# Small loads moved to later pairs, and the second weight unit put behind the whole first one, at the entry of a four-block network

### Which function is being tuned?

```python
def rms_norm(x, gain):
    xf = x.astype(jnp.float32)
    xf = xf * lax.rsqrt(jnp.mean(xf * xf, axis=-1, keepdims=True) + RMS_EPS)
    return (xf * gain.astype(jnp.float32)).astype(x.dtype)

def swiglu(x, w_gate, w_up, w_down):
    return (jax.nn.silu(x @ w_gate) * (x @ w_up)) @ w_down
...
    for l in range(DEPTH):
        x = x + 0.5 * swiglu(rms_norm(x, norm_ffn1[l]), ffn1_w_gate[l], ffn1_w_up[l], ffn1_w_down[l])
        x = x + hybrid_mixer(rms_norm(x, norm_mix[l]), w_in[l], w_proj_dil[l], w_proj_sb[l],
                             w_out[l], cos, sin)
        x = x + 0.5 * swiglu(rms_norm(x, norm_ffn2[l]), ffn2_w_gate[l], ffn2_w_up[l], ffn2_w_down[l])
```

### What does the change do?

The 20 parameter loads go out three at a time behind each unit load of pairs 2 to 4; the table goes out in four column parts, one behind the down unit of each of the pairs 6 to 9, and its two readers wait for four arrivals. At the first entry `FIRST_LAG` becomes 8, so TensorE takes all eight chunks of the first unit and then all eight of the second; the matmul that spreads the row scales (`first_rstd`) comes behind the second unit's fifth chunk. ScalarE and VectorE make the input halves 5, 6 and 7 ahead of splitting the second unit.

```diff
-FIRST_LAG = 4
+FIRST_LAG = KC
+PAR_FROM, PAR_EACH = 2, 3
+C1_AT_PAIR = (6, 7, 8, 9)
...
+            def small(p, n):
+
+                at = (3 * (p - PAR_FROM) + n) * PAR_EACH
+                for dst, src in par_loads[at:at + PAR_EACH] if p >= PAR_FROM else ():
+                    sp.dma_start(dst, src).then_inc(par_in, 16)
...
+                first = (l, s0) == (0, 0) and uses is uses1
                 for p in range(1, PAIRS):
                     load(2, UNIT, uses(l, s0) + p - 1, cols(w_gate, l, p * UC))
-                    if (l, s0, p) == (0, 0, 1) and uses is uses1:
-                        for dst, src in par_loads:
-                            sp.dma_start(dst, src).then_inc(par_in, 16)
-                        sp.dma_start(consts[:, 0:C1_N], c1_in).then_inc(c1_in_s, 16)
+                    if first:
+                        small(p, 0)
                     load(0, UNIT, uses(l, s0) + p, cols(w_up, l, up0 + p * UC))
+                    if first:
+                        small(p, 1)
                     load(1, UNIT, uses(l, s0) + p, rows(w_down, l, (p - 1) * UC, UC // P))
+                    if first:
+                        small(p, 2)
+                        if p in C1_AT_PAIR:
+                            part = C1_AT_PAIR.index(p)
+                            x = slice(C1_N * part // len(C1_AT_PAIR), C1_N * (part + 1) // len(C1_AT_PAIR))
+                            sp.dma_start(consts[:, x], c1_in[:, x]).then_inc(c1_in_s, 16)
...
-                after()
+                if not first:
+                    after()
                 for k in range(KC - lag, KC):
                     chunk(1, k)
+                    if first and k == KC // 2:
+                        after()
...
                 high(4)
-                split_hi(1, 0)
                 high(5)
                 high(6)
                 high(7)
+                split_hi(1, 0)
...
                 low(4)
-                split_lo(1, 0)
                 low(5)
                 low(6)
                 low(7)
+                split_lo(1, 0)
```

More of the change, by code:

```diff
@@ L1043, in mixer1 @@
                 plain_start([(slot(i), u(i)) for i in range(2)], 3 * l + 1)
-                pe.wait_ge(c1_in_s, 16)
+                pe.wait_ge(c1_in_s, 16 * len(C1_AT_PAIR))
                 for i in range(2, M1_PROJ):
@@ L2201, in masked @@
                         dve.tensor_tensor(d, s, m, ALU.mult).then_inc(sb_step, 1)
-                dve.wait_ge(c1_in_s, 16)
+                dve.wait_ge(c1_in_s, 16 * len(C1_AT_PAIR))
                 for i in range(M1_PROJ):
```

### What does the profiler show before the change?

One profiled execution on the slowest core, in us unless ns is written; L12 is line 12 of the kernel. 1 busy time (PEld: TensorE's weight loads), 2 busy tenths in 40 slices (PEclk: granted clock), 3 DMA queues, 4 the chain that ended last, 5 costly groups with the idle time before them and its releaser, 6 DMA issues.

```text
span 2099.3 us, 39834 instructions
## 1 busy us (share of the span) xinstructions
PE 2074.1 (99%) x17419; PEld 2000.6 (95%) x17419; DVE 1481.5 (71%) x1748; ACT 1109.0 (53%) x1360; POOL 134.7 (6%) x126
## 2 busy tenths in 40 slices
PE   8999999999999999999999999999999999999998
PEld 8999999999999999999999999999999989999998
DVE  5556866655655586675557998768777899767776
ACT  5444364534544446453444576756555375756555
POOL 0001000100100000010000000001001000001100
PEclk9999999999999999999999999999999999999999
DMA  8555544566565664366655544446664554445652
GB/s 266 186 183 179 187 143 139 187 198 200 166 216 182 201 190 160 101 199 223 223 181 161 173 140 147 153 161 202 207 198 141 170 181 154 133 151 177 201 200 101
DMA packets 287631, 370.62 MB, mean 177 GB/s; under 512 B 10674, under 2 KB 259682, under 8 KB 287330
## 3 DMA queue, kind: packets, MB, share of 16 engines
q1 hardware_dynamic: 281426, 361.47, 53.2%
q10 hardware_dynamic: 6032, 6.61, 1.0%
HBM read 365.43 MB, written 1.05 MB: 175 GB/s over the span
## 4 chain that ended last, share of the span: by engine, by line
PE 80%; DVE 14%; ACT 3%; issue 1%; DMA 1%; ACTq 0%; SPq 0%; DVEq 0%; POOL 0%
PE ps L648 24%; PE ps L650 23%; PE ps L649 23%; DVE wlo L1980 5%; DVE sq L2622 3%; ACT whi L1372 1%; PE ps L808 1%; PE ps L806 1%; PE ps L804 1%; PE ps L708 1%; PE ps L963 1%; ACTq L1589 0%; PE ps L1149 0%; PE ps L990 0%; PE ps L1182 0%
## 5 line engine op out<-in xcount | busy, mean ns | idle before, releaser
L648 PE MATMUL ps<-hhi,whi 128*128 128x256 f32 x3774 | 1060.9, 281 | 9.7 <-DVE hlo L1986 3.1
L1980 DVE TENSOR_TENSOR wlo<-raw,whi 128x2048 fp32r<-128x2048 f32 (+1 forms) x345 | 781.1, 2264 | 386.2 <-ACT whi L1372 386.1
L649 PE MATMUL ps<-hlo,whi 128*128 128x256 f32 x3774 | 1046.5, 277 | 0.0
L650 PE MATMUL ps<-hhi,wlo 128*128 128x256 f32 x3774 | 1046.5, 277 | 0.0
L1372 ACT ACTIVATE whi<-raw 128x2048 fp32r<-128x2048 f32 (+1 forms) x347 | 653.1, 1886 | 634.4 <-PE ps L650 515.5
L648 PEld LDWEIGHTS ps<-hhi,whi 128*128 128x128 f32 x3774 | 708.7, 188 | 21.8 <-issue 6.3
L649 PEld LDWEIGHTS ps<-hlo,whi 128*128 128x128 f32 x3774 | 709.5, 188 | 2.2 <-issue 1.4
L650 PEld LDWEIGHTS ps<-hhi,wlo 128*128 128x128 f32 x3774 | 708.8, 188 | 0.3
L648 PE MATMUL ps<-hidhi,whi 128*128 128x256 f32 x880 | 243.7, 277 | 0.3 <-DVE hidlo L2401 0.3
L649 PE MATMUL ps<-hidlo,whi 128*128 128x256 f32 x880 | 243.5, 277 | 0.0
L650 PE MATMUL ps<-hidhi,wlo 128*128 128x256 f32 x880 | 243.4, 277 | 0.0
(11 more groups left out here) (318 smaller groups left out, 2173.9 us busy)
## 6 DMA issues: line engine op xcount, KB each, us to landing
raw<-in_ffn_w_up SPq DMA_DIRECT2D x88, 1024.0 KB, 5.3
raw<-in_w_in SPq DMA_DIRECT2D x68, 1024.0 KB, 5.2
raw<-in_ffn_w_down SPq DMA_DIRECT2D x66, 1024.0 KB, 4.9
raw<-in_ffn_w_gate SPq DMA_DIRECT2D x43, 1024.0 KB, 5.4
raw<-in_w_gate SPq DMA_DIRECT2D x32, 1024.0 KB, 5.4
raw<-in_w_branch SPq DMA_DIRECT2D x16, 1024.0 KB, 4.9
raw<-in_nsa_cmp_w SPq DMA_DIRECT2D x8, 1024.0 KB, 5.4
raw<-in_w_out SPq DMA_DIRECT2D x6, 1024.0 KB, 4.9
```

The costliest lines, as they stand in the source:

```text
L648: pe.matmul(o, w_hi, m_hi, start=start, stop=False, skip_group_check=True)
L649: pe.matmul(o, w_hi, m_lo, start=False, stop=False, skip_group_check=True)
L650: return pe.matmul(o, w_lo, m_hi, start=False, stop=stop, skip_group_check=True)
L1980: dve.tensor_tensor(wlo[:, slot, 0:n], raw[:, slot, 0:n], whi[:, slot, 0:n].bitcast(F32), ALU.subtract) \
```

### How fast was the old version?

| | |
|---|---|
| time, median of 3 runs | 2106.9 us (2104.59 to 2109.13) |
| profiled execution | 2101.07 us, span 2099.3 us |
| TensorE matmul busy | 2074.1 us (99%) |
| TensorE weight load busy | 2000.6 us (95%) |
| VectorE, ScalarE, GpSimd busy | 1481.5, 1109.0, 134.7 us |
| DMA | 370.62 MB, mean 177 GB/s |
| TensorE busy in the first 200 us | 193.27 us |
| granted clock from 10 to 15 us, from 15 to 20 us | 0.69, 1.00 of full speed |

### What was expected?

TensorE was taken as the bound (2074.1 of 2099.3 us busy), so only its early waits could be regained: 1.1 + 1.2 + 1.5 - 0.3 = 3.5 us, or 0.17%, giving 2103.4 us, range 2099.5 to 2107.5 us.

### What happened to the run time?

About level: a run takes 0.29% less time than it did.

| | before | changed |
|---|---|---|
| time, median of 22 runs | 2104.27 us (2097.41 to 2111.76) | 2099.2 us (2091.96 to 2103.45) |
| ratio | | 0.9971, 95% interval 0.9960 to 0.9982 |
| profiled execution, span | 2099.3 us | 2090.1 us |
| TensorE matmul busy | 2074.1 us | 2066.8 us |

By the ratio the change makes the kernel 6.1 us faster (2104.27 x 0.0029; by the interval 3.8 to 8.4 us); the two medians lie 5.1 us apart. Single runs of one kernel lie up to 14 us apart here, so a difference of two spans says little, and what the change did is read from the entry.

A forecast was written before the change was run, and what follows sets the result against it.

The forecast's parts named there:

- input half 5: Entry: TensorE's 1.1 us wait, because this half sits behind the second unit's split, was to go.
- the second unit's split: Entry: TensorE's 1.2 us wait for this 2.28 us VectorE work was to go; it would run from near 14.5 to 16.8 us.
- the loads put into pairs 2 to 9: SyncE: about 0.4 us each, three in a row 1.2 us, against unit loads waiting several us for their slot; counted as nothing.
- The up unit's issue: SyncE: next up unit issued near 12.8 us instead of 17.70, landing before ScalarE asks for it.
- One new wait: Entry: TensorE ends the first unit about 16.7 us, the second unit's split near 16.8; 0.1 to 0.4 us expected.
- The third wait: TensorE's 1.5 us stop behind the late next up unit, for which ScalarE idles 3.19 us; forecast to go in full.
- The entry itself: The terms for input half and second unit's split, less the new wait: 1.1 + 1.2 - 0.3 us.
- the first term: The 1.1 us in the forecast sum: TensorE's entry wait for input half 5, expected to be gained back.
- within 0.2%: Whole kernel: time changes by less than 4.2 us, called likeliest at 0.64; faster 0.31, slower 0.05.
- The strongest rival: Nine pairs: moved loads delay a unit load, its split comes late, 0.5 us wait each; 1 us slower; no separate chance given.

### Why the prediction fell short

**Main cause of the outcome.** In the first trace the kernel before went through its entry on a chain through the next up unit: SyncE had 20 parameter loads and a 1088 KB table to issue ahead of it, ScalarE waited until 26.54 us for it, and TensorE could start that unit's block only at 32.76 us, however early it had finished the work in front. With the new order alone TensorE finished that work 2.7 us sooner, waited 4.15 us instead of 1.5, and began the block at 32.68 us: nothing gained, ratio 1.0003. With the loads moved alone the ratio was 0.9997. With both, the split starts at 21.02 us, the wait is gone, and both traces of the changed kernel are ahead behind the up block of pair 1, by 4.3 us between the means. The ratio is then 0.9971, in a second comparison 0.9976. The two halves of the change are therefore worth more together than the sum of each alone. Of what stood ahead of the up unit, the table put back alone left the split at 21.04 us, the 20 parameter loads put back alone moved it to 22.80 us with a wait of 0.24 us, and both together to 26.48 us with 4.15 us.

**Right: which stops shrink, and that the moved loads are free.** It was forecast that the waits for input half 5 (1.1 us), for the second unit's split (1.2 us) and for the up unit (1.5 us) go, and that the loads put into pairs 2 to 9 cost nothing. The up unit's wait is gone in full, and no wait of TensorE is left between 17 and 60 us. The up unit's issue was forecast near 12.8 us and came at 12.47.

**Wrong: what is left at the entry.** One new wait of 0.1 to 0.4 us was forecast; two are left, 0.27 and 0.68 us. TensorE was to be busy with the first unit until about 16.7 us and was done at 15.90, while the second unit's split ended at 16.5 us (forecast 16.8). By the wait rows alone the sum would then have been 2.9 us (1.1 + 1.2 + 1.5 - 0.27 - 0.68), further below the gain than the forecast: the rows are not the price of the stops.

**Wrong: the size of the sum.** The prediction took 1.1 + 1.2 + 1.5 - 0.3 = 3.5 us, the wait rows as they stand. Progress is counted here by TensorE's weight loads: the 27th opens the entry, the 115th lies just ahead of its end, the 301st lies behind the up block of pair 1, in every kernel. The first traces give 4.7 us of earlier progress at the 301st (47.17 less 42.43 us), and 4.3 us between the means of two. Two terms were too small. The third wait was priced at 1.5 us and gave 1.8 us: from the 115th to the 301st load the kernel before takes 22.91 us and the changed one 21.08. A wait row begins only when the matmul before it is over, 0.28 us after its start, while running matmuls start 0.11 us apart, so each row leaves out at least 0.17 us of what the stop costs; the first matmul behind it is also longer, 0.39 us. The entry itself was priced at 2.0 us (1.1 + 1.2 - 0.3) and gave 2.6 us (14.67 against 12.08 us from the 27th to the 115th load). The safer sum was in the same trace: the second unit could start its remaining work at 17.45 us with 66 matmuls to go in the kernel before, and at 16.58 us with 48 to go now, and 18 matmuls at 0.11 us plus that head start less the 0.3 us by which this execution began earlier make 2.6 us. The 1.1 us of the first term was also what one execution showed: TensorE ran at half clock ahead of that wait, and in two traces of the same order at full clock there (the second of the kernel before, and the one with the loads moved alone) the wait was 2.4 and 2.1 us.

**Wrong: where the sum was hung.** The range of 2099.5 to 2107.5 us was laid around 2106.9 us, the median of three runs of the kernel before, less 3.5 us; over 22 runs its median is 2104.27, 2.6 us lower. With that median the predicted gain of 3.5 us gives 2100.8 us. So of the 4.2 us between the forecast 2103.4 and the measured 2099.2 us, 2.6 us are the level, and 1.6 us are the gain (5.1 us between the medians against 3.5). The measured 2099.2 us lies just below the range, and the gain of 6.1 us (3.8 to 8.4 by the interval) was above the 4.2 us at which the forecast set "within 0.2%". More runs on one occasion would not have settled the level either: on two other occasions the median of the kernel before was 2100.11 us (23 runs) and 2099.89 us (13 runs).

**Open: the last 1 to 2 us.** A second comparison of the same two kernels gave 2095.79 against 2099.89 us, ratio 0.9976, or 5.0 us. Between the 4.3 us seen in the traces and the measured 5.0 and 6.1 us stand 0.7 and 1.8 us, less than either interval is wide. Runs of the changed kernel had a mean granted clock of 0.9987 (22 runs) and 0.9983 (9), those of the kernel before on two occasions 0.9977 (23) and 0.9972 (13); 0.001 of 2100 us is 2 us of full-clock work. In the second comparison the runs with a mean clock of 0.998 (four of each kernel) lie 2.8 us apart, those with 0.997 (eight and two) 5.3 us, so a gain is there at equal clock too. What raises the mean clock is open: with the loads moved alone it was 0.9974, with the new order alone, whose wait of 4.15 us is the longest of all, 0.9982. Nor is the clock all that differs from run to run: behind the 2201st weight load the eight traces ran at a granted clock of 1.00 until the last 4 us and took 1821.7 to 1830.5 us for the same work.

The strongest rival was that small loads between the unit loads of nine pairs delay a split and give TensorE 0.5 us of waiting in each, 1 us slower in all. It didn't come about: in the changed kernel's first trace TensorE has no wait from 17 to 187 us, past the last of these loads, and from the 301st to the 1501st weight load the kernels with and without such loads take the same 138.9 us. The change puts such loads into seven pairs, 2 to 4 and 6 to 9, so even by its own price that way would have come out level.

### What carries over to other kernels?

Before adding up the waits at a stage, ask for each what would end it if the one in front were gone. A wait further on that hangs on a transfer can absorb every gain made ahead of it, so a transfer that the next stage needs goes out before everything that is needed only later; bytes and issues ahead of it add up once the slack is used. To price a stop, count the start-to-start gap or how much work is left behind it at a given time, not the idle time of the row, and look at more than one trace. Hang a small forecast on a difference to the kernel before and not on a level: the medians of the kernel before differed by 4.4 us between occasions.

### What did the runs show of the hardware?

- SyncE's issue of most of the small parameter loads took 0.3 to 0.6 us each. With the 20 of them ahead of the next unit load, that load went out 4.5 us later (16.99 us, against 12.45 us where only the table stood there): the issues ran from 5.5 to 16.95 us, and the unit's slot came free near 12.5 us.
- TensorE is 99% busy, and still the granted clock fell to half within the first 50 us in five of the eight traces, for 3.4 or 6.8 us, in or just behind a wait: after 1.3 us (at 9.7 us in the first trace of the kernel before, at 9.6 us in the second of the changed kernel), after 2.4 us (at 15.1 us in the second trace of the kernel before), after 2.1 and 1.2 us (at 17.3 us with only the loads moved), and within one of 4.15 us (at 31.1 us with only the order changed). The first wait of 1.3 us passed without it in the other six traces. What a stretch costs depends on what is behind it. In the second trace of the kernel before, the 6.8 us at 15.1 us put TensorE 2.0 us behind the first trace, and only 0.15 us of that was left at the 301st weight load, where a stop of 1.8 us had fallen away. The 6.8 us at 248.6 us in the first trace cost about 3.1 us (the changed kernel's first trace, without it, is 4.74 us ahead at the 2001st weight load and 7.87 us at the 2201st). The Trainium skill, "TensorE: Matmul & The Clock Gate", section "Terms", puts the penalty at the throttled time multiplied by one less the ratio, which makes an estimate of 3.4 us for 6.8 us at one half; the stretch at 248.6 us agrees, with 3.1 us.
- At a granted clock of 1.00 and without a wait TensorE's pace still differed from run to run: from 24 to 40 us the two traces of the changed kernel held 146 and 141 matmuls. No run here shows why.
- One transfer's time differed too: the same up unit, behind the same 20 loads and the table, landed 8.8 us after its issue in the first trace of the kernel before (17.70 to 26.52 us) and 7.9 us in the second (17.52 to 25.37 us).
